# Feed-forward products of a two-layer encoder as 2x2 blocks with seven block products

### What is the reference?

```python
D_MODEL, SEQ, DEC_SEQ, D_FF, EPS = 1024, 512, 512, 2816, 1e-6

def rms_norm(x, g):
    return x * lax.rsqrt(jnp.mean(x * x, axis=-1, keepdims=True) + EPS) * g

def swiglu_ffn(h, w_gate_up, w_down):
    gu = jnp.einsum('btd,df->btf', h, w_gate_up)
    g, u = gu[..., :D_FF], gu[..., D_FF:]
    return jnp.einsum('btf,fd->btd', jax.nn.silu(g) * u, w_down)

for i in range(2):
    h = rms_norm(x, norm_mix[i])
    x = x + (pool_mixer(h, ...) if i == 0 else attention_mixer(h, ...))
    h = rms_norm(x, norm_ffn[i])
    x = x + swiglu_ffn(h, ffn_w_gate_up[i], ffn_w_down[i])
```

### What does the change do?

The change touches the two feed-forward stages. Each product is written as a 2x2 product of blocks and computed with seven block products in place of eight, with sums of blocks before and after.

**Gate/up, per chunk.** The weights of one chunk form blocks A11, A12 (up half, features 0 to 511 and 512 to 1023) and A21, A22 (gate half); the normed stream forms B11, B21 (batch 0, the same halves of features) and B12, B22 (batch 1). With S1 = A21 + A22, S2 = S1 - A11, S3 = A11 - A21, S4 = A12 - S2 and T1 = B12 - B11, T2 = B22 - T1, T3 = B22 - B12, T4 = B21 - T2 the seven products are P1 = A11 B11, P2 = A12 B21, P3 = S4 B22, P4 = A22 T4, P5 = S1 T1, P6 = S2 T2, P7 = S3 T3; each is 4 x 3 = 12 matmuls. P1, P6, P7 and P4 pile up in one bank, P5 and P3 in a second, P2 has a third; ACT copies the bank's state between them (`snap_p1`, `snap_u2`, and `snap_p5` for the second bank) and DVE adds the copies to other banks (`add_c11`, `add_c12`, `add_c22`, one for each of three outputs). Two sets of three banks alternate. B11, B21, T1 to T4 and B22 are made once per stage (4 pieces of 128x512 each) and kept, as high and low parts. POOL makes the weight sums S1 to S4 of chunks 0 and 1, and the pieces of T3 and T4; DVE makes the weight sums from chunk 2 on (`block_sums`) and the other pieces.

**Down.** The hidden activations of two chunks form the moving blocks. DVE makes their sums (`pair_sums`), and SP stores the seven blocks to DRAM (`act_d`, 256 KB each, L351) as they come and loads them again for the down product. This runs after all chunks as 7 x 6 blocks (`down_block`): a block is one of the seven products over two pairs of chunks, 24 matmuls, and the last of each product has one pair, 12 matmuls. The weights are loaded as A11, A12, A21, A22 per block (512 KB); POOL makes their sums in place, 24 instructions per layer, of 128x1024 but for the last of each kind. Per block ACT casts weights and activations (`block_hi`), DVE subtracts (`block_lo`). `add_rows` adds a finished product's four banks to `x`.

**Elsewhere.** The stages are written out instead of looped. Batch 0 of `x` is complete after the sixth of the seven products, so the attention norm of batch 0 starts inside the stage of layer 0, and 12 of 16 output transposes inside that of layer 1. Ahead of a stage POOL makes block sums of the first chunk between its sums of squares.

The core of the diff, with the indentation reduced by 12:

```diff
@@ -202,82 +209,237 @@
+def store_even(layer, i):
...
+    sp.wait_ge(act1, NF * layer + i + 1)
+    store(layer, j, "B11", tiles[1])
+    sp.wait_ge(t_1, NPAIR * layer + j + 1)
+    store(layer, j, "T1", tiles[2])
+def store_odd(layer, i):
...
+    sp.wait_ge(act1, NF * layer + i + 1)
+    store(layer, j, "B21", act_y[1])
+    sp.wait_ge(act0, NF * layer + i + 1)
+    store(layer, j, "B22", act_y[0])
+    sp.wait_ge(t_3, NPAIR * layer + j + 1)
+    store(layer, j, "T3", act_tiles(layer, i - 1)[0])
+    sp.wait_ge(t_2, NPAIR * layer + j + 1)
+    store(layer, j, "T2", act_y[2])
+    sp.wait_ge(t_4, NPAIR * layer + j + 1)
+    store(layer, j, "T4", act_y[3])
...
+    for i in range(3, NF):
+        if i + 1 < NF:
+            load_gu(layer, i + 1, 0)
+        if (i - 1) % 2 == 0:
+            store_even(layer, i - 1)
+        else:
+            store_odd(layer, i - 1)
+        if i + 1 < NF:
+            load_gu(layer, i + 1, 1)
+    for jj in range(4):
+        load_wd(layer, "A11", jj)
+    for k in range(3):
+        load_act(layer, k)
+    for jj in range(4, NBLK):
+        load_wd(layer, "A11", jj)
+    store_odd(layer, NF - 1)
+    later = [("A12", jj) for jj in range(NBLK)]
+    for jj in range(NBLK):
+        later += [("A21", jj), ("A22", jj)]
+    for k in range(3, N_BLOCK):
+        load_act(layer, k)
+        for name, jj in later[2 * (k - 3):2 * (k - 2)]:
+            load_wd(layer, name, jj)
@@ -494,116 +629,136 @@
+def gate_up(layer, i, k):
+    n = NF * layer + i
+    p, moving, where = {1: (G_A11, "B11", 0), 2: (G_A12, "B21", 1), 3: (G_S4, "B22", 2), 4: (G_A22, "T4", 0),
+                        5: (G_S1, "T1", 2), 6: (G_S2, "T2", 0), 7: (G_S3, "T3", 0)}[k]
+    out = g_bank[i % 2][where]
+    h = H[layer][moving]
+    if k == 1 and i >= 2:
+        pe.wait_ge(s_g0, n - 1)
+    elif k == 2 and i >= 2:
+        pe.wait_ge(c11, n - 1)
+    elif k == 5 and i >= 2:
+        pe.wait_ge(c12, n - 1)
+    elif k == 6:
+        pe.wait_ge(s_p1, n + 1)
+    elif k == 3:
+        pe.wait_ge(s_p5, n + 1)
+    elif k == 7:
+        pe.wait_ge(s_u2, n + 1)
+    elif k == 4:
+        pe.wait_ge(c22, n + 1)
+    pe.wait_ge(f_lo, split_no(layer, i, p))
+    for j in range(4):
+        if i == 0:
+            pe.wait_ge(h_lo, 28 * layer + 4 * ("B11", "B21", "T1", "T2", "B22", "T3", "T4").index(moving) + j + 1)
+        whi, wlo = ring[:, p, 0, j * P:(j + 1) * P], ring[:, p, 1, j * P:(j + 1) * P]
+        for t, (w, m) in enumerate(three(whi, wlo, h[:, j, 0, :], h[:, j, 1, :])):
+            ins = pe.matmul(out[:, :], w, m, start=k in (1, 2, 5) and j == 0 and t == 0,
+                            stop=k in (2, 3, 4) and j == 3 and t == 2, skip_group_check=True)
+    ins.then_inc(d_p[k], 1)
...
+def down_block(layer, k):
+    q, jj = k // NBLK, k % NBLK
+    banks = d_bank[0 if q in (0, 2, 4, 6) else 1]
+    pe.wait_ge(w2_lo, N_BLOCK * layer + k + 1)
+    pe.wait_ge(a2_lo, N_BLOCK * layer + k + 1)
+    n = blk_len(k)
+    for f in range(n):
+        first = jj == 0 and f == 0
+        for m in range(4):
+            if first and q == 0 and m == 2:
+                pe.wait_ge(c11, NF * (layer + 1))
+            elif first and q == 0 and m == 3:
+                pe.wait_ge(c12, NF * (layer + 1))
+            elif first and q == 1 and m == 3:
+                pe.wait_ge(s_g0, NF * (layer + 1))
+            elif first and q >= 2:
+                pe.wait_ge(rows_added, 28 * layer + 4 * (q - 2) + m + 1)
+            whi, wlo = w2[:, k % 3, f, 0, m * P:(m + 1) * P], w2[:, k % 3, f, 1, m * P:(m + 1) * P]
+            s = (k + 1) % 3
+            for t, (w, h) in enumerate(three(whi, wlo, a2[:, s, f, 0, :], a2[:, s, f, 1, :])):
+                ins = pe.matmul(banks[m][:, :], w, h, start=q in (0, 1, 3) and first and t == 0,
+                                stop=q in (1, 5, 6) and jj == NBLK - 1 and t == 2, skip_group_check=True)
+            if jj == NBLK - 1:
+                ins.then_inc(rows_done, 1)
+    if jj < NBLK - 1:
+        ins.then_inc(block_done, 1)
...
+def swiglu(layer):
+    k = 2 * layer + 1
+    gate_up(layer, 0, 1)
+    mean_square(k, 1, bank[7])
+    gate_up(layer, 0, 2)
+    gate_up(layer, 1, 1)
+    gate_up(layer, 0, 5)
+    gate_up(layer, 1, 2)
+    gate_up(layer, 1, 5)
+    gate_up(layer, 0, 6)
+    gate_up(layer, 0, 3)
+    gate_up(layer, 1, 6)
+    gate_up(layer, 0, 7)
+    gate_up(layer, 1, 3)
+    gate_up(layer, 0, 4)
+    gate_up(layer, 1, 7)
+    gate_up(layer, 2, 1)
+    gate_up(layer, 1, 4)
+    for i in range(2, NF):
+        if i > 2:
+            gate_up(layer, i, 1)
+        gate_up(layer, i, 5)
+        gate_up(layer, i, 6)
+        gate_up(layer, i, 3)
+        gate_up(layer, i, 7)
+        gate_up(layer, i, 2)
+        gate_up(layer, i, 4)
+    for b in range(N_BLOCK):
+        if layer == 0 and b == N_BLOCK - NBLK + 2:
+            mean_square(2, 0, bank[1])
+        if layer == 1 and N_BLOCK - NBLK < b < N_BLOCK - NBLK + 4:
+            u = 4 * (b - (N_BLOCK - NBLK + 1))
+            for i in range(u, u + 4):
@@ -862,86 +1152,107 @@
+    for i in range(2, NF):
+        if i > 2:
+            silu_0(layer, i - 1)
+            w_split(layer, i, G_A22)
+            snap_p1(layer, i)
+            if i + 1 < NF:
+                w_split(layer, i + 1, G_A11)
+        snap_p5(layer, i)
+        if i + 1 < NF:
+            w_split(layer, i + 1, G_S1)
+        snap_u2(layer, i)
+        if i + 1 < NF:
+            w_split(layer, i + 1, G_S2, 2)
+        silu_1(layer, i)
+        if i + 1 < NF:
+            w_split(layer, i + 1, G_S3, 2)
+    block_hi(layer, 0)
+    block_hi(layer, 1)
+    silu_0(layer, NF - 1)
@@ -1090,64 +1405,238 @@
+def pair_sums(layer, i):
+    n, t = NF * layer + i, act_tiles(layer, i)
+    dve.wait_ge(act0, n + 1)
+    dve.wait_ge(act1, n + 1)
+    if i % 2 == 0:
+        nc.vector.tensor_tensor(t[2][:, :], t[0][:, :], t[1][:, :], ALU.subtract).then_inc(t_1, 1)
+        return
+    e, j = act_tiles(layer, i - 1), NPAIR * layer + i // 2
+    nc.vector.tensor_tensor(e[0][:, :], t[0][:, :], e[0][:, :], ALU.subtract).then_inc(t_3, 1)
+    dve.wait_ge(t_1, j + 1)
+    nc.vector.tensor_tensor(t[2][:, :], t[0][:, :], e[2][:, :], ALU.subtract).then_inc(t_2, 1)
+    dve.wait_ge(t_2, j + 1)
+    nc.vector.tensor_tensor(t[3][:, :], t[1][:, :], t[2][:, :], ALU.subtract).then_inc(t_4, 1)
...
+def block_sums(layer, i):
...
+    unit_landed(dve, layer, i, 0)
+    unit_landed(dve, layer, i, 1)
+    dve.wait_ge(f_lo, split_no(layer, i, G_A11))
+    dve.wait_ge(f_sum, s)
+    nc.vector.tensor_tensor(up[:, 0:T], up[:, 0:T], gate[:, 0:T], ALU.subtract).then_inc(f_sum, 1)
+    nc.vector.tensor_tensor(gate[:, 0:T], gate[:, 0:T], gate[:, T:2 * T], ALU.add).then_inc(f_sum, 1)
+    dve.wait_ge(f_lo, split_no(layer, i - 1, G_S4))
+    dve.wait_ge(f_sum, s + 1)
+    nc.vector.tensor_tensor(s_tmp[:, 0, :], gate[:, T:2 * T], up[:, 0:T], ALU.subtract).then_inc(f_sum, 1)
+    dve.wait_ge(f_sum, s + 3)
+    nc.vector.tensor_tensor(s_tmp[:, 1, :], up[:, T:2 * T], s_tmp[:, 0, :], ALU.subtract
+                            ).then_inc(f_sum, 1)
...
+def block_lo(layer, k):
+    q, jj, n = k // NBLK, k % NBLK, blk_len(k)
+    dve.wait_ge(w2_hi, N_BLOCK * layer + k + 1)
+    src = s2_of(jj) if q == 2 else wd[("A11", "A12", "", "A21", "A11", "A12", "A22")[q]][:, blk(k), :]
+    nc.vector.tensor_tensor(w2[:, k % 3, 0:n, 1, :], src, w2[:, k % 3, 0:n, 0, :].bitcast(F32),
+                            ALU.subtract).then_inc(w2_lo, 1)
+    dve.wait_ge(a2_hi, N_BLOCK * layer + k + 1)
+    s = (k + 1) % 3
+    nc.vector.tensor_tensor(a2[:, s, 0:n, 1, :], raw2[:, act_slot(layer, k), 0:n, :],
+                            a2[:, s, 0:n, 0, :].bitcast(F32), ALU.subtract).then_inc(a2_lo, 1)
@@ -1229,98 +1718,126 @@
+    inverse(2 * layer + 1, 1)
+    b1_full(layer, 0)
+    t1_full(layer, 0)
+    for j in range(1, 4):
+        b1_full(layer, j)
+        t1_full(layer, j)
+        t1_lo(layer, j - 1)
+    t1_lo(layer, 3)
+    w_split(layer, 1, G_A12)
+    add_c11(layer, 0)
...
+    for i in range(2, NF):
+        if i > 2:
+            hidden_0(layer, i - 1)
+            w_split(layer, i, G_A22)
+            pair_sums(layer, i - 1)
+            if i + 1 < NF:
+                w_split(layer, i + 1, G_A11)
+                block_sums(layer, i + 1)
+        if i + 1 < NF:
+            w_split(layer, i + 1, G_S1)
+        add_c12(layer, i)
+        if i + 1 < NF:
+            w_split(layer, i + 1, G_S2, 2)
+        add_c22(layer, i)
+        hidden_1(layer, i)
+        add_c11(layer, i)
+        if i + 1 < NF:
+            w_split(layer, i + 1, G_S3, 2)
+    block_lo(layer, 0)
+    block_lo(layer, 1)
+    hidden_0(layer, NF - 1)
+    pair_sums(layer, NF - 1)
+    for k in range(2, 38):
+        block_lo(layer, k)
+        if k > 6 and k % 6 == 1:
+            add_rows(layer, k // 6 - 1)
@@ -1525,27 +2061,98 @@
+    for jj in range(NBLK):
+        part = blk(jj)
+        pool.wait_ge(w2_lo, N_BLOCK * layer + jj + 1)
```

(64 more changed lines are left out.)

1201 lines of the change are left out of this document (759 added, 442 removed).

### What did one profiled run look like?

How to read it: one execution, slowest core, us unless ns; L and a number is a source line. 1 busy time by engine, 2 the same in 40 slices (tenths; PEclk the granted TensorE clock), 3 DMA queues, 4 the chain that set the end, 5 groups by cost and what they waited for, 6 DMA issues and landing times.

```text
span 1947.0 us, 21720 instructions
## 1 busy us (share of the span) xinstructions
PE 1884.5 (97%) x8533; PEld 1548.3 (80%) x8533; DVE 913.0 (47%) x1276; ACT 530.3 (27%) x821; POOL 148.4 (8%) x123
## 2 busy tenths in 40 slices
...
PEclk9999999999999999899999999999999999999999
...
DMA packets 145201, 107.14 MB, mean 55 GB/s; under 512 B 4418, under 2 KB 134516, under 8 KB 145140
## 3 DMA queue, kind: packets, MB, share of 16 engines
q1 hardware_dynamic: 145140, 106.31, 18.1%
...
## 4 chain that ended last, share of the span: by engine, by line
PE 45%; DVE 2%; ACT 2%; issue 2%; DVEq 0%; ACTq 0%
PE bank L402 44%; DVE raw_max L1393 1%; ACT pt_hi L1052 1%; PE bank L686 1%; DVE pt_lo L1447 0%; ACT w_hi_t L771 0%; PE bank L575 0%; DVE nmax L1399 0%; DVE w_lo_t L1114 0%; ACT L967 0%; ACT tmp L957 0%; ACT prob L1019 0%; DVE tmp L1120 0%; ACT tmp L956 0%; DVE o_lo L1472 0%
## 5 line engine op out<-in xcount | busy, mean ns | idle before, releaser
L402 PE MATMUL bank<-half_hi,w_hi_t 128*128 128x512 f32 x1600 | 634.8, 397 | 17.7 <-DVE half_lo L1135 11.2
L402 PE MATMUL bank<-half_lo,w_hi_t 128*128 128x512 f32 x1600 | 627.0, 392 | 0.0
L402 PE MATMUL bank<-half_hi,w_lo_t 128*128 128x512 f32 x1600 | 626.9, 392 | 0.0
L402 PEld LDWEIGHTS bank<-half_hi,w_hi_t 128*128 128x128 f32 x1600 | 302.5, 189 | 89.9 <-DVE half_lo L1135 17.0
L1266 DVE TENSOR_TENSOR tmp<-tmp,bank 128x512 f32<-128x512 f32 x88 | 60.5, 688 | 648.1 <-PE bank L402 419.5
L402 PEld LDWEIGHTS bank<-half_hi,w_lo_t 128*128 128x128 f32 x1600 | 302.7, 189 | 63.7
L402 PEld LDWEIGHTS bank<-half_lo,w_hi_t 128*128 128x128 f32 x1600 | 302.9, 189 | 62.4 <-issue 1.4
L1279 DVE TENSOR_TENSOR x<-bank,x 128x512 f32<-128x512 f32 x352 | 237.0, 689 | 168.9 <-PE bank L402 168.9
L402 PE MATMUL bank<-act_hi,w_hi_t 128*128 128x512 f32 x704 | 277.0, 393 | 0.0
L402 PE MATMUL bank<-act_lo,w_hi_t 128*128 128x512 f32 x704 | 274.5, 390 | 0.0
L402 PE MATMUL bank<-act_hi,w_lo_t 128*128 128x512 f32 x704 | 274.3, 390 | 0.0
...
## 6 DMA issues: line engine op xcount, KB each, us to landing
raw<-in_ffn_w_gate_up SPq DMA_DIRECT2D x88, 512.0 KB, 4.1
raw<-in_ffn_w_down SPq DMA_DIRECT2D x44, 512.0 KB, 3.6
raw<-in_attn_w_qkv SPq DMA_DIRECT2D x24, 512.0 KB, 4.0
raw<-in_attn_w_o SPq DMA_DIRECT2D x16, 512.0 KB, 4.1
...
xin<-in_x_prompt SPq DMA_DIRECT2D x4, 512.0 KB, 4.9
xin<-in_x_sample SPq DMA_DIRECT2D x4, 512.0 KB, 10.3
out_y_prompt<-yout SPq DMA_DIRECT2D x4, 512.0 KB, 3.3
```

Source lines behind the costliest of these rows:

```text
L402: ins = pe.matmul(out, w, m, start=first and i == 0, stop=last and i == n - 1)
```

### How long did it take before?

| what | value |
|---|---|
| median of three runs | 1951.06 us (1950.07 to 1951.08) |
| span of the profiled execution | 1947.0 us, 4.1 below the median |
| PE | 1884.5 us busy, 97%, 8533 matmuls |
| DVE | 913.0 us, 47% |
| ACT | 530.3 us, 27% |
| POOL | 148.4 us, 8% |
| DMA | 107.14 MB, 18.1% of 16 engines' span |

### Did it help?

Change in run time: -5.4%.

The change takes 1845.69 us (1842.84 to 1849.37, four runs) against 1951.07 for the kernel before: a ratio of 0.946 (0.944 to 0.947), 105 us less. The forecast was 1830, with 1795 to 1885 as its range.

A forecast was written before the change was run, and what follows sets the result against it. The prediction took TensorE (PE), working 1884.5 of 1947.0 us, as the bound. Its terms, -180.3 + 22 + 20 + 9 + 3 + 20 - 14 - 1, gave -121.3, hence 1830 us; range 1795 to 1885.

The forecast's parts named there:

- 792 matmuls fewer: Both feed-forward stages: 396 matmuls per layer removed at 0.2276 us each, -180.3 us.
- first chunks, both layers: Start of each feed-forward stage: PE waits for POOL's squares and DVE's list, +22 us in layer 0, +20 in layer 1.
- steady chunks: Later gate/up chunks: gate load behind five stores delays the fifth product, 0.5 us in each of 18 even chunks, +9 us.
- into the down stage: Gate/up to down: first weight loads wait for the last chunk's moving blocks, 2.7 us in layer 1, 0.3 in layer 0, +3.
- in the down stage: Down blocks: POOL's weight sums and DVE's differences take turns, 10 us lost per layer, +20, ends 0 and 36.
- after layer 0: Layer 0's stage to the first query projection: batch 0's norm done earlier, about 32 us instead of 46, -14 us.
- end and mixing: Kernel end and mixing stage: 12 of 16 output transposes move inside, smaller last stores, one more for POOL sums, -1 us.
- the rival of slower matmuls: Feed-forward groups: each opens with waits, 392 groups x 0.1 = 39 us at worst, 1869 us; chance 0.04.
- Two ready products queued behind: Layer 0's first chunks: PE idles 8 us at batch 1's mean square while two products stand ready behind it.
- Rival 3: Gate/up chunks: gate load behind stores bounds every chunk, 2035 us at 10.3 us landing, change loses past 8.0; chance 0.06.
- Rival 1: Down stages and first chunks: POOL and DVE hardly meet, down stages lose nothing, starts 8 us less each, 1794; chance 0.18.
- Rival 2: Stage starts, down stages, chunks: 1.2 GHz after waits, full wide turns; 8 us per start, 16, 10 more, 1872; chance 0.2.

The follow-up runs named there:

- e4: Changed kernel with POOL's four sums of chunk 1 and eight pieces of T3 and T4 cut to one column at each stage start: median 1826.46 us (-19.2).
- e9: Changed kernel with DVE making the eight products x times gain times reciprocal of batch 1 twice at each stage start: median 1855.43 us (+9.7).
- e1: Changed kernel with layer 0's mean square of batch 1 placed behind three products (36 matmuls instead of 12): median 1849.76 us (+4.1).
- e2: Changed kernel with both loads of the next gate/up chunk issued before the stores of the chunk before: median 1828.90 us (-16.8).
- e3: Changed kernel with POOL's 24 down-weight sums per layer cut to one column per 512, third product reading A22 for S2: median 1820.07 us (-25.6).
- e6: Changed kernel with DVE instead of POOL making the down-weight sums, one or two per block from the ninth block on: median 1822.85 us (-22.8).

### Why was the prediction right, and where it was off?

The forecast held: its sign, its range, and where PE would wait. It lay 16 us low. By its own steps:

| term | predicted | measured |
|---|---|---|
| 792 matmuls fewer | -180.3 | -180.3 at the same pace |
| first chunks, both layers | 45, less 3.4 that the old start lost | 55.0, less 11.7 that the old stages lost |
| steady chunks | +9 | +15.9 |
| into the down stage | +3 | +2.1 |
| in the down stage | +20 | +22.3 |
| after layer 0 | -14 | -10.5 |
| end and mixing | -1 | -1.7 - 2.2 + 0.1, and 5.0 for transposes inside the stage |

Of the 16 us, 7 are the steady chunks, 3.5 the way out of layer 0's stage, some 2 each the down stages and the ends with their transposes. The starts lost 10 us more than forecast and still leave less than 2 of the 16, by luck: the old stages too had lost 8 us more than the 3.4 that the forecast took off.

**Matmuls.** A product of 12 starts every 2.72 us without a wait, 0.2267 each: no slower in small groups. Only a product behind a wait takes some 0.14 longer, and few of them wait, so the rival of slower matmuls falls.

**First chunks.** The mechanism was right: the list of DVE behind the reciprocal, lengthened by POOL (runs e4 and e9). Two steps were wrong. "Two ready products queued behind" the mean square were not ready (run e1); that cost the sum nothing, since it went by DVE's list. And the path's last link was another. The output block 22 of chunk 0 (`add_c22`, the second row) was added at 127.8, as forecast (DVE's rows, layer 0):

```profile
114.11 5.74 DVE L1522 TENSOR_TENSOR h_B<-f_t,h_B 128x512 fp32r<-128x512 f32 x4
...
127.76 0.69 DVE L1574 TENSOR_TENSOR tmp<-bank,tmp 128x512 f32<-128x512 f32 x1 [1.15 <-PE bank L659]
```

But PE did not wait for this add: DVE waited there for PE. PE's last wait is for the pieces of the moving block B22 (116.02 above), which end at 119.85, and in its order seven products follow the one with B22, (1,6), (0,7), (1,3), (0,4), (1,7), (2,1) and (1,4) as (chunk, product). 7 x 2.72 from the end of that product at 122.0 is 141.1, the measured end of the 180 matmuls. The forecast's add with its four products would have ended at 139.3; that the two paths lie 2 us apart is luck. Of the 6 us that layer 0 lost beyond the 25, 2.2 are this end against the middle of 137 to 141, 2.0 the stage's start at 69.1 in place of 71.1, and 1 a slip of the sum: 180 matmuls need 41.0 us, not 42.

**Steady chunks.** The place, the chain and its times were right to 0.1 us; the loss per chunk was taken from the median landing, and the late landings among stores, with 1.7 us of lower clock behind one of them, made it 0.9 for 0.5. Putting the load first removed it (run e2). The forecast's own lengths behind the landing add up to 11.1, not 11.3, which would have left a loss of 0.2 per chunk. Rival 3 is the same mechanism at landings that didn't come: 5.0 us in the median against the 8.0 from which it decided.

**Down stage.** A turn was put at 2.6 + 0.7 = 3.3 us and is 3.35, if by other parts: DVE's whole 1.22 and 2.13 of POOL. 10 per layer was taken between 0 and 18; 11.3 and 11.0 came. Runs e3 and e6 show that it is POOL and nothing else: there the 924 matmuls lose 0.2 us in layer 0 and nothing in layer 1. Rival 1, in which the two hardly meet, falls.

**After layer 0.** The chain was read 4 us too short. From batch 1's reciprocal on it is as before (DVE's row before, then now):

```profile
822.70 3.34 DVE L1120 RECIPROCAL tmp<-tmp 128x512 f32<-128x512 f32 x1
...
765.40 3.34 DVE L1456 RECIPROCAL tmp<-tmp 128x512 f32<-128x512 f32 x1
```

22.8 us lie between it and the projection, at 845.50 before and at 788.19 now. What shrank is the way from the end of the stage's last matmul, at 752.6, to it, which is now 12.8; which instruction of that way the reading left out wasn't tried, so the cause of these 4 us stays open.

**Rival 2**, worse starts and a lower clock, was half right: the starts were 10 us worse together, and the clock was at its lower level behind the wait of 8.52 us, as it said; but there the next wait, 4.58 for T1, hid it (see the end). The chances as stated add up to 1.01.
